# Six column tiles of two projections computed as three fp32r products in place of one fp32 product

## The chip, the cores and the metric

The kernel runs on one core of a Trainium2 chip. The metric is the device time of one execution in microseconds, here as the median of several executions. TensorE multiplies matrices, VectorE and ScalarE work on elements, GpSimd (POOL) builds masks, and SyncE (SP) issues the loads.

## The reference

Two blocks run one after the other on 256 tokens of width 1024: the first has a conformer branch, a two-way state-space branch and experts, the second has linear and windowed attention and a product-key layer. 16 tokens are put ahead in the first, so its matrices have T = 272 columns. The part that matters here is its beginning:

```
u = rms_norm(h, w_norm_mix)                       # 272 x 1024
proj = einsum('btd,dk->btk', u, w_in)
conf_a, conf_g = proj[..., :1024], proj[..., 1024:2048]
xbc, z, dt, gates = further columns of proj
c = conf_a * sigmoid(conf_g)
c = depthwise_conv(c, w_conf_dw, b_conf_dw)       # 31 taps
xbc = silu(depthwise_conv(xbc, w_ssm_conv, b))    # 7 taps
y = bidir_ssd(xbc, dt, ...)                       # state-space scans
```

All of it is float32.

## The kernel before

Activations lie transposed, 128 channels on the partitions and 272 tokens along a row. A **tile** is one product of 128 columns of a weight matrix with all of u: eight matmuls of 128x128 by 128x272 into one of two PSUM banks, used in turn. `plan_mixer` (L183) lists the tiles in the order of their execution: 24 of xbc and one of dt, then 16 of a and g in pairs (a0 a1, g0 g1, a2 a3, g2 g3 and so on), 32 of z and gate in a loop over 16 pairs of heads, and then the output projections ("conf", "ssm", "out"). Weights come in units of 1 MB that hold two tiles, through a ring of four slots; every second unit belongs to w_ada, whose products (`ada_products`, L619) TensorE makes behind each second tile of a and g. SP issues the load of a unit when the unit four places earlier has been used (`tiled`, or `ada_done`).

The order on each engine is written out by hand, with semaphores between them.

- TensorE, `proj(t)` (L579): waits for the weights and for the evacuation of tile t-2, and makes the eight products in fp32 (L598). For the output projections it makes three groups of eight fp32r products instead (L610, L615): upper weights by upper input, upper weights by lower input, lower weights by upper input. In the stage of a and g (loop at L721, index i) transposes of x (`turn_x`) come behind tiles 6 to 11 and the first decay rows behind tile 12.
- ScalarE: `evacuate(t)` (L787) copies a bank out; `store_x` (L817) copies the transposes out; `gate_sigmoid(half)` (L812) makes the tanh of four tiles of g, the first half behind tile 7. `round_weights(n)` (L780) rounds one weight tile (128x1024) to fp32r into one of two buffers. It waits for the unit's load and, from the third on, until the part before has been used (`hi_used`, `w_lo`). Its loop over a and g is at L876.
- VectorE: two kinds of depthwise convolution, by 7 and by 31 taps, each step being one tap for four tiles; `lower_weights(n)` (L405) subtracts the upper part from the weights in place. Ahead of the pair loop it makes the whole 7-tap convolution, then 13 steps (CONV_BEFORE) of the 31-tap one, whose first step waits for the tanh (L372), then `scale_x(0)` and the first two products of decay and cb (`weigh`, L391). The other steps are spread over the pair loop.

The input for the three products of the output projections is split by ScalarE and VectorE in the same way.

Of the kernel before, what the change touches and what calls it, by code (L numbers as in the profile page):

```python
# [15 lines left out]
P = 128  # L16
F32 = mybir.dt.float32
F32R = mybir.dt.float32r
U32 = mybir.dt.uint32
ACT = mybir.ActivationFunctionType  # L20
ALU = mybir.AluOpType
# [3 lines left out]
KT = D // P  # L25
SEQ = 256
META = 16
T = META + SEQ
# [11 lines left out]
IT = INNER // P  # L40
# [182 lines left out]
def mixer(nc, s):  # L223
# [10 lines left out]
             "a", "summed", "upper", "sums", "cs2", "turned", "cs", "conv", "xsilu", "cb", "cb_out", "xt", "xt_out", "clean", "sig",  # L234
             "c", "ada", "ada_out", "ada_sent", "ada_t", "xd", "row", "hsq", "router", "relu", "exped", "weighted", "pair", "y_out", "zsilu",
             "y_mid", "squared", "y_sum", "conf", "centred", "centred2", "scaled", "silu", "gates", "ystd", "merged",
             "w_hi", "w_lo", "hi_used", "y_hi", "y_lo", "c_hi", "c_lo", "m_hi", "m_lo")
    (init, masks, squared0, sum0, std0, normed, tiled, evac_a, evac_d, neg, exp, w_out, log_out, aexp,
     a_ready, summed, upper, sums, cs2_ready, turned, cs_ready, conv_done, xsilu, cb, cb_out, xt, xt_out, clean, sig_done,
     c_ready, ada_done, ada_out, ada_sent, ada_t, xd_ready, row, hsq, router, relued, exped, weighted, pair_done, y_out, z_done,  # L240
     y_mid, squared, y_sum, conf_done, centred, centred2, scaled, silus, gates_done, ystd, merged_step,
     w_hi, w_lo, hi_used, y_hi, y_lo, c_hi, c_lo, m_hi, m_lo) = (
        s.sem(f"mix_{k}") for k in names)
    h_in, small_in = [s.sem(f"mix_h_in{q}") for q in range(2)], s.sem("mix_small_in")
    by_act = pos["var", 0] + 1
# [11 lines left out]
    first_pair_tile = pos["z", 0]  # L257

    parts, parts_of = [], {}
    for t, (kind, _, unit, c) in enumerate(tiles):  # L260
        if kind in ("conf", "ssm", "out"):
            parts_of[t] = []
            for k0 in range(0, IT if kind == "ssm" else KT, KT):
                parts_of[t].append(len(parts))
                parts.append((unit, k0, c))
# [3 lines left out]
        return w.view(unit, slots)[:, k0:k0 + KT, c:c + P]  # L269

    def upper_part(n):
        return s.w_hi[:, n % 2, :].rearrange("p (k c) -> p k c", k=KT)

    square_rows = s.xbc[:, :, :].rearrange("p k t -> p (k t)")[:, 0:KT * T].rearrange("p (k t) -> p k t", k=KT)
    lngrid = s.cpad[:, :, 0:T]
# [7 lines left out]
    with nc.Block() as block:  # L283
# [58 lines left out]
        def _(dve):  # L342
# [21 lines left out]
            def conv_ssm(ms):  # L364
                dve.wait_ge(evac_a, pos["x", ms[-1]] + 1)
                for _ in convolve(s.xpad, s.xbc, ms, s.col("ssm_w"), s.col("ssm_b"), SSM_TAPS, conv_done):
                    pass

            def conv_conf():
                for half in range(2):  # L370
                    ms = range(4 * half, 4 * half + 4)
                    dve.wait_ge(sig_done, half + 1)  # L372
                    if half == 0:

                        dve.tensor_scalar(s.col("conf_w"), s.col("conf_w"), 0.5, None, ALU.mult)
                    part = s.cpad[:, 4 * half:4 * half + 4, CONF_PAD:CONF_PAD + T]
                    link(dve.scalar_tensor_tensor(part, s.conf[:, 4 * half:4 * half + 4, :], 1.0, part, ALU.add, ALU.mult))
                    yield
                    yield from convolve(s.cpad, s.conf, list(ms), s.col("conf_w"), s.col("conf_b"), CONF_TAPS, conf_done)
# [97 lines left out]
                last.then_inc(cb_out, 1)  # L477
            conv_ssm([8, 9, 10, 11])
            conv_ssm([12, 13, 14, 15])
            conv = conv_conf()  # L480
            for _ in range(CONV_BEFORE):
                next(conv, None)
            dve.wait_ge(xt_out, 12)
            scale_x(0)
# [93 lines left out]
        def _(pe):  # L578
            def proj(t):  # L579
                kind, m, unit, c = tiles[t]  # L580
                if unit is not None:
                    wt = w.wait(pe, unit)
                if t >= 2:
                    pe.wait_ge(*evac[t - 2])
                bank = ps[:, t % 2, :]
                if kind == "dt":
                    for j, (t0, n) in enumerate(TT):
                        for k in range(KT):
                            last = pe.matmul(bank[0:n, j * 64:j * 64 + 64], s.u[:, k, t0:t0 + n], wt[:, k, :],
                                             start=k == 0, stop=k == KT - 1)  # L590
                elif kind in ("sum", "var"):
                    pe.wait_ge(*((conf_done, KT) if kind == "sum" else (centred2, 1)))
                    src = s.conf if kind == "sum" else lngrid
                    for k in range(KT):
                        last = pe.matmul(bank[:, 0:T], s.ones[:, :], src[:, k, :], start=k == 0, stop=k == KT - 1)
                elif t not in parts_of:
                    for k in range(KT):
                        last = pe.matmul(bank[:, 0:T], wt[:, k, c:c + P], s.u[:, k, :], start=k == 0, stop=k == KT - 1)  # L598
                else:

                    hi, hi_sem, lo, lo_sem = {"conf": (s.conf_hi, c_hi, s.conf_lo, c_lo), "ssm": (s.y_hi, y_hi, s.y_lo, y_lo),
                                              "out": (s.m_hi, m_hi, s.u_lo, m_lo)}[kind]
                    for n in parts_of[t]:
                        k0 = parts[n][1]
                        pe.wait_ge(w_hi, n + 1)
                        for src, sem in ((hi, hi_sem), (lo, lo_sem)):
                            for k in range(KT):
                                if m == 0:
                                    pe.wait_ge(sem, k0 + k + 1)
                                last = pe.matmul(bank[:, 0:T], upper_part(n)[:, k, :], src[:, k0 + k, :],  # L610
                                                 start=src is hi and k0 + k == 0, stop=False)
                        last.then_inc(hi_used, 1)
                        pe.wait_ge(w_lo, n + 1)
                        for k in range(KT):
                            last = pe.matmul(bank[:, 0:T], weights_of(n, s.t1_lower)[:, k, :], hi[:, k0 + k, :],  # L615
                                             start=False, stop=n == parts_of[t][-1] and k == KT - 1)
                last.then_inc(tiled, 1)
# [161 lines left out]
        def _(act):  # L779
# [86 lines left out]
            for t in range(pos["dt", 0] + 1, pos["a", 0]):  # L866
# [7 lines left out]
                if t == pos["x", 15]:  # L874
                    x_silu(0, 16)
            for i, t in enumerate(range(pos["a", 0], first_pair_tile)):  # L876
                evacuate(t)
                if i == 3:
                    x_silu(8, 24)
                if 6 <= i < 12:  # L880
                    store_x(2 * i - 12)
                    store_x(2 * i - 11)
                if i == 7:
                    gate_sigmoid(0)
                if i == 13:
                    act.wait_ge(cs_ready, 1)
                    act.wait_ge(clean, 1)
                    decays(0)
                if i == 14:
                    decays(1)  # L890
            gate_sigmoid(1)
            for p in range(PAIRS):
                t = pair_tiles(p)
                if p + 1 < PAIRS:
                    decays(2 * p + 2)
                evacuate(t[0])
                if p == 14:
                    act.wait_ge(centred, 1)
                    act.activation(lngrid, s.conf[:, :, :], ACT.Square).then_inc(centred2, 1)
                if p + 1 < PAIRS:  # L900
                    decays(2 * p + 3)
                else:

                    act.wait_ge(pair_done, PAIRS)
                    for n in range(2):
                        round_weights(n)
                    for k in range(KT):
                        act.wait_ge(scaled, k + 1)
                        act.activation(s.conf[:, k, :], s.conf[:, k, :], ACT.Silu, bias=s.col("ln_b")[:, k:k + 1]).then_inc(silus, 1)
                        act.wait_ge(silus, k + 1)  # L910
                        act.activation(s.conf_hi[:, k, :], s.conf[:, k, :], ACT.Copy).then_inc(c_hi, 1)
                evacuate(t[1])
                squares(WEIGHED.get(p - 1, ()))
                if p == 13:
                    evacuate(pos["sum", 0])
                if p == 14:
                    evacuate(pos["var", 0])
# [1383 lines left out]
def build_program(nc, d, out):  # L2301
    s = Core()
    s.nc, s.d, s.out = nc, d, out
    with ExitStack() as whole:
# [57 lines left out]
        with ExitStack() as stage:  # L2362
            sb = opener(stage)
            with ExitStack() as inner:


                sb2 = opener(inner)
                sb2("cb_parts", [P, GROUPS, SCAN_ALL])
                flat = sb2("xpad_parts", [P, XT * (T + 2 * SSM_PAD)], F32R)
                at = 2 * SLOT - GROUPS * SCAN_ALL  # L2370
                s.conf_hi = flat[:, at:at + KT * T].rearrange("p (k t) -> p k t", k=KT)
                s.m_hi, s.conf_lo = sb2("gate_parts", [P, 2 * KT, T], F32R), sb2("conf_parts", [P, KT, T], F32R)
                s.y_lo = sb2("xbc_parts", [P, XT, T], F32R)

            s.cb, s.xpad = sb("cb", [P, GROUPS, SCAN_ALL]), sb("xpad", [P, XT, T + 2 * SSM_PAD])
# [4 lines left out]
            flat = s.ring_parts[:, 2:4, :].rearrange("p q n -> p (q n)")  # L2380
            s.y_hi = flat[:, 0:IT * T].rearrange("p (k t) -> p k t", k=IT)
            s.w_hi = flat[:, IT * T:IT * T + 2 * KT * P].rearrange("p (b n) -> p b n", b=2)
            flat = ring[:, 2:4, :].rearrange("p q n -> p (q n)")
            s.zs = flat[:, 0:IT * T].rearrange("p (k t) -> p k t", k=IT)
            decay = flat[:, IT * T:IT * T + DECAYS * SCAN_ALL]
# [124 lines left out]
```

## Time and profile before

| | |
|---|---|
| time, median of 3 executions | 2513.68 us (2512.99 to 2517.57) |
| profiled execution, its own time | 2511.89 us |
| its span | 2509.8 us |
| TensorE busy | 2355.4 us (94%) |
| VectorE busy | 1193.3 us (48%) |
| ScalarE busy | 714.9 us (28%) |
| HBM traffic over the span | 269 GB/s |

The profile is of one execution. PE is TensorE, PEld its weight loads, DVE VectorE, ACT ScalarE. Times in timelines count from the span's start; a row of a timeline is a run of like instructions, with its start, its length to the last end, and their number. Matmuls overlap, so the distance from start to start tells more than the durations. An fp32 matmul stands in the trace as two records.

### The profile page before, as it was taken

To read this page: it belongs to the slowest core of one execution; us is meant where nothing else is said; L and a number is where in the kernel's file an instruction comes from. 1 tells how busy PE (TensorE), PEld (TensorE's weight loads), DVE (VectorE), ACT (ScalarE), POOL (GpSimd) and SP (SyncE) were. 2 spreads that over 40 slices of the span, in tenths; PEclk is the share of its full clock that TensorE was granted. 3 is DMA by queue.
4 is the path that set the end of the run, shared out by engine and by line. 5 is a ranking of instruction groups with operands and counts; after the bars stand their busy time and mean duration, and the time that the engine had idled before them with its cause. 6 is when DMAs were issued, how large, how long until landed. Compare 5 with 4: busy or idle time off the path is not lost. (4 is left out here: it accounts for less than half of the span.)

```text
span 2509.8 us, 34901 instructions
## 1 busy us (share of the span) xinstructions
PE 2355.4 (94%) x14193; PEld 1578.7 (63%) x14193; DVE 1193.3 (48%) x2438; ACT 714.9 (28%) x1261; POOL 22.5 (1%) x38
## 2 busy tenths in 40 slices
PE   8999999989998998889898879999999999999998
PEld 6787778963222222222222237889999999888887
DVE  5667985631111111111111125248887776788887
ACT  2125566420000000000000012324454444455554
POOL 1000000000000000000000000000000000000000
PEclk9999999989999999999999989899999999999999
DMA  5365555748999999999999981314775555787775
GB/s 167 113 218 169 170 170 172 250 181 344 429 427 428 428 427 428 427 428 428 427 428 428 427 334 63 122 68 151 224 224 181 174 176 179 250 242 243 241 242 162
DMA packets 205423, 677.07 MB, mean 270 GB/s; under 512 B 15072, under 2 KB 137200, under 8 KB 180336
## 3 DMA queue, kind: packets, MB, share of 16 engines
q1 hardware_dynamic: 205296, 675.30, 72.9%
q8 instruction: 89, 1.46, 0.2%
q14 instruction: 38, 0.31, 0.0%
HBM read 657.40 MB, written 17.83 MB: 269 GB/s over the span
## 5 line engine op out<-in xcount | busy, mean ns | idle before, releaser
L1078 PE MATMUL ps<-ring,tokens 128*34 128x512 f32 x1248 | 273.6, 593 | 16.6 <-DMA ring<-in_w_up 16.6
L598 PE MATMUL ps<-u,ring 128*128 128x272 f32 x1120 | 267.8, 395 | 3.0 <-DVE ring L422 2.9
L1256 DVE TENSOR_TENSOR first_room<-first_room,ps 98x512 f32<-98x512 f32 x32 | 21.8, 682 | 503.7 <-PE ps L1078 503.7
L2113 PE MATMUL ps<-m_hi,row_hi 128*128 128x256 f32 x1024 | 256.4, 288 | 0.8 <-ACT peer_s L2179 0.8
L2113 PE MATMUL ps<-m_lo,row_hi 128*128 128x256 f32 x1024 | 250.7, 283 | 0.0
L598 PEld LDWEIGHTS ps<-u,ring 128*128 128x128 f32 x1120 | 209.2, 190 | 49.6 <-issue 7.2
L1078 PE MATMUL ps<-extra_early,tokens 128*34 128x512 f32 x752 | 195.9, 672 | 16.1 <-DMA extra_early<-in_w_gate 12.1
L1078 PEld LDWEIGHTS ps<-ring,tokens 128*34 128x34 f32 x1248 | 72.3, 112 | 214.9 <-issue 184.7
L1095 PE MATMUL ps<-ring,first_room 128*34 128x512 f32 x768 | 179.6, 614 | 25.6 <-DVE first_room L1260 22.9
L2113 PEld LDWEIGHTS ps<-m_hi,row_hi 128*128 128x128 f32 x1024 | 195.7, 191 | 1.6 <-issue 1.0
L2113 PEld LDWEIGHTS ps<-m_lo,row_hi 128*128 128x128 f32 x1024 | 196.1, 191 | 0.0
L1945 DVE TENSOR_TENSOR row_lo<-u,row_hi 128x1024 fp32r<-128x1024 f32 x128 | 156.7, 1224 | 54.3 <-ACT row_hi L2200 53.9
L1945 DVE TENSOR_TENSOR row_lo<-rows,row_hi 128x1024 fp32r<-128x1024 f32 x128 | 156.6, 1224 | 52.1 <-ACT row_hi L2200 51.5
L1163 ACT ACTIVATE first_room<-ps 98x512 f32<-98x512 f32 x32 | 17.3, 594 | 519.2 <-PE ps L1078 519.2
L2200 ACT ACTIVATE row_hi<-u 128x1024 fp32r<-128x1024 f32 x128 | 135.3, 1057 | 85.7 <-PE ps L2126 85.7
L2200 ACT ACTIVATE row_hi<-rows 128x1024 fp32r<-128x1024 f32 x128 | 135.3, 1057 | 84.9 <-PE ps L2126 84.9
L1078 PEld LDWEIGHTS ps<-extra_early,tokens 128*34 128x34 f32 x752 | 46.7, 125 | 159.2 <-issue 125.6
L1264 DVE TENSOR_TENSOR h<-h,ps 128x272 f32<-128x272 f32 x128 | 56.0, 438 | 188.6 <-PE ps L1105 187.6
L2116 PE MATMUL ps<-m_hi,row_lo 128*128 128x256 f32 x1024 | 143.7, 283 | 0.0
L2126 PE MATMUL ps<-row_hi,act_lo 128*128 128x512 f32 x512 | 137.0, 389 | 0.7 <-DVE act_lo L1979 0.7
L2126 PE MATMUL ps<-row_hi,act_hi 128*128 128x512 f32 x512 | 136.9, 389 | 0.0
L2126 PE MATMUL ps<-row_lo,act_hi 128*128 128x512 f32 x512 | 136.8, 389 | 0.0
(419 smaller groups left out, 3171.2 us busy)
## 6 DMA issues: line engine op xcount, KB each, us to landing
ring<-in_w_down SPq DMA_DIRECT2D x48, 2048.0 KB, 22.5
ring<-in_w_up SPq DMA_DIRECT2D x47, 2048.0 KB, 24.5
extra_early<-in_w_gate SPq DMA_DIRECT2D x31, 2048.0 KB, 19.6
ring<-in_w_gate SPq DMA_DIRECT2D x31, 2048.0 KB, 24.7
ring<-in_w_in SPq DMA_DIRECT2D x36, 1024.0 KB, 5.5
extra_early<-in_w_up SPq DMA_DIRECT2D x16, 2048.0 KB, 25.7
extra_early<-in_w_down SPq DMA_DIRECT2D x16, 2048.0 KB, 25.5
rows<-in_peer_u SPq DMA_DIRECT2D x64, 512.0 KB, 3.7
```

Of the source, the lines that this page charges most:

```text
L598: last = pe.matmul(bank[:, 0:T], wt[:, k, c:c + P], s.u[:, k, :], start=k == 0, stop=k == KT - 1)
L1078: last = pe.matmul(s.ps[HALF * j:HALF * j + CAP, 2 * c + u % 2, :], s.tokens[:, 2 * (u // 2) + k, :], rows[k][:, 1024 * c + 512 * j:1024 * ...
L1095: last = pe.matmul(s.ps[HALF * half:HALF * half + CAP, 5, :], s.hidden_t[:, c, q, HALF * j:HALF * j + CAP], wd[q // 2][:, 1024 * (q % 2) + ...
L1163: act.activation(s.silu[:, c, :], s.ps[0:PAIR, 2 * c, :], ACT.Silu).then_inc(silu, 1)
L1256: dve.tensor_tensor(s.hidden[:, c, :], s.silu[:, c, :], s.ps[0:PAIR, 2 * c + 1, :], ALU.mult)\
L1264: dve.tensor_tensor(s.h[:, m, :], s.h[:, m, :], s.ps[:, 6 + m % 2, 0:T], ALU.add).then_inc(added, 1)
L1945: dve.tensor_tensor(s.row_lo[:, i % 2, :], s.rows[i % ROWS], s.row_hi[:, i % 2, :].bitcast(F32), ALU.subtract).then_inc(lo_done, 1)
L2113: pe.matmul(out, hi[:, P * k:P * k + P], m[:, k, :], start=k == 0 and m is s.m2_hi, stop=False)
L2116: last = pe.matmul(out, lo[:, P * k:P * k + P], s.m2_hi[:, k, :], start=False, stop=k == KT - 1)
L2126: last = pe.matmul(s.ps[:, 4 + 2 * q + half, :], a[:, j % 2, P * q:P * q + P], v[:, 512 * half:512 * half + 512], start=j == 0 and sem is ...
L2200: act.activation(s.row_hi[:, i % 2, :], s.rows[i % ROWS], ACT.Copy).then_inc(hi_done, 1)
```

## The change

Tiles 6 to 11 of the 16 of a and g (g2, g3, a4, a5, g4, g5) are made as three groups of eight fp32r products. ScalarE rounds u (128x2176) ahead of the evacuation of tile 2, and each of the six weight tiles ahead of the evacuation two tiles earlier. VectorE makes the lower part of u and of the first three weight tiles between the two convolutions, and of the other three between steps of the 31-tap convolution. The new parts lie in memory that holds z, and half of the gates, later; the weights' lower parts are made in place. The parts of the output projections count from six on.

```diff
     parts, parts_of = [], {}
+    mid = range(pos["a", 0] + 6, pos["a", 0] + 12)
     for t, (kind, _, unit, c) in enumerate(tiles):
-        if kind in ("conf", "ssm", "out"):
+        if t in mid or kind in ("conf", "ssm", "out"):
...
     def upper_part(n):
-        return s.w_hi[:, n % 2, :].rearrange("p (k c) -> p k c", k=KT)
+        return (s.w_hi_mid if n < len(mid) else s.w_hi)[:, n % 2, :].rearrange("p (k c) -> p k c", k=KT)
...
             conv_ssm([12, 13, 14, 15])
+            dve.wait_ge(u_hi, 1)
+            dve.tensor_tensor(s.u_lo_mid[:, :, :], s.u[:, :, :], s.u_hi_mid[:, :, :].bitcast(F32), ALU.subtract).then_inc(u_lo, 1)
+            for n in range(3):
+                lower_weights(n)
             conv = conv_conf()
-            for _ in range(CONV_BEFORE):
+            for i in range(CONV_BEFORE):
+                if i % 2 == 1 and 3 + i // 2 < len(mid):
+                    lower_weights(3 + i // 2)
                 next(conv, None)
...
                     hi, hi_sem, lo, lo_sem = {"conf": (s.conf_hi, c_hi, s.conf_lo, c_lo), "ssm": (s.y_hi, y_hi, s.y_lo, y_lo),
-                                              "out": (s.m_hi, m_hi, s.u_lo, m_lo)}[kind]
+                                              "out": (s.m_hi, m_hi, s.u_lo, m_lo)}.get(kind, (s.u_hi_mid, u_hi, s.u_lo_mid, u_lo))
+                    if t == mid[0]:
+                        pe.wait_ge(u_lo, 1)
...
             for i, t in enumerate(range(pos["a", 0], first_pair_tile)):
+                if t == mid[0] - 4:
+                    act.activation(s.u_hi_mid[:, :, :], s.u[:, :, :], ACT.Copy).then_inc(u_hi, 1)
+                if t + 2 in mid:
+                    round_weights(parts_of[t + 2][0])
                 evacuate(t)
...
-                    for n in range(2):
+                    for n in range(len(mid), len(mid) + 2):
                         round_weights(n)
```

## Rows read from the trace of the kernel before

**Rows 1.** The page: its span, and TensorE's busy time, share of the span and instructions.

```profile
span 2509.8 us, 34901 instructions
...
PE 2355.4 (94%) x14193; PEld 1578.7 (63%) x14193; DVE 1193.3 (48%) x2438; ACT 714.9 (28%) x1261; POOL 22.5 (1%) x38
```

**Rows 2.** Windows: length, busy PE, PEld, DVE, ACT, POOL, clock, DMA share, GB/s.

```profile
150.00:200.00 50.00, 50.00 (x600) 40.73 (x598) 24.56 (x54) 19.34 (x40) 0.00 (x0) 1.00 0.68 212
200.00:400.00 200.00, 195.25 (x1953) 142.97 (x1950) 161.12 (x329) 112.26 (x267) 0.00 (x0) 1.00 0.55 170
600.00:1400.00 800.00, 717.21 (x2996) 218.76 (x2996) 86.33 (x178) 26.71 (x50) 5.38 (x13) 0.93 1.00 424
```

**Rows 3.** Timeline of TensorE, stage of a and g: start, length, instructions.

```profile
151.74 3.93 PE L598 MATMUL ps<-u,ring 128*128 128x272 f32 x16
155.51 1.04 PE L667 MATMUL ps<-ident,xbc 128*128 128x128 f32 x8
156.38 3.83 PE L598 MATMUL ps<-u,ring 128*128 128x272 f32 x16
160.15 1.07 PE L630 MATMUL ps<-ring,c_act 128*1 128x64 f32 x64
...
162.08 3.83 PE L598 MATMUL ps<-u,ring 128*128 128x272 f32 x16
...
180.62 1.07 PE L630 MATMUL ps<-ring,c_act 128*1 128x64 f32 x64
```

**Rows 4.** Timeline of TensorE, output projections of conf and ssm.

```profile
430.88 1.16 PE L610 MATMUL ps<-xpad_parts,ring_parts 128*128 128x272 f32 x8
...
433.88 1.16 PE L610 MATMUL ps<-xpad_parts,ring_parts 128*128 128x272 f32 x8
...
448.84 1.27 PE L615 MATMUL ps<-ring_parts 128*128 128x272 f32 x8 [0.79 <-DVE ring_parts L407]
```

**Rows 5.** Timeline of TensorE, last output projection.

```profile
500.53 1.28 PE L610 MATMUL ps<-gate_parts,ring_parts 128*128 128x272 f32 x8
501.65 1.17 PE L610 MATMUL ps<-u_lo,ring_parts 128*128 128x272 f32 x8
...
503.66 0.63 PE L765 MATMUL ps<-ones,conf 128*128 128x1 f32 x6
```

**Rows 6.** Timeline of ScalarE, stage of a and g.

```profile
138.64 0.40 ACT L805 ACTIVATE conf<-ps 128x272 f32<-128x272 f32 x1 [4.47 <-PE ps L598]
...
162.81 1.11 ACT L814 ACTIVATE conf<-conf 128x1088 f32<-128x1088 f32 x1
```

**Rows 7.** Groups of 400 to 525 us by line: busy, mean ns, idle before.

```profile
L407 DVE TENSOR_TENSOR ring_parts<-ring,ring_parts 128x1024 fp32r<-128x1024 f32 x32 | 39.0, 1220 | 6.3 <-ACT ring_parts L785 6.2
L785 ACT ACTIVATE ring_parts<-ring 128x1024 fp32r<-128x1024 f32 x32 | 33.8, 1058 | 41.2 <-PE ps L610 35.8 <-DVE ring_parts L407 3.4 <-issue 1.9
```

**Rows 8.** SP's issues, and the loads' size and median time to landing (125 to 205).

```profile
142.30 0.37 SPq L118 DMA_DIRECT2D ring<-in_w_in  x1
...
150.84 0.37 SPq L118 DMA_DIRECT2D ring<-in_w_in  x1
...
ring<-in_w_ada SPq DMA_DIRECT2D x9, 1024.0 KB, 8.4
ring<-in_w_in SPq DMA_DIRECT2D x8, 1024.0 KB, 5.5
```

**Rows 9.** Timeline of VectorE, stage of a and g.

```profile
132.16 10.11 DVE L354 SCALAR_TENSOR_TENSOR xbc<-xpad,small,xbc 128x272 f32<-128x272 f32 x24
163.96 0.29 DVE L375 TENSOR_SCALAR small<-small 128x248 f32<-128x248 f32 x1 [21.69 <-ACT conf L814]
...
165.49 1.41 DVE L351 TENSOR_SCALAR conf<-cpad,small 128x272 f32<-128x272 f32 x4
166.82 18.23 DVE L354 SCALAR_TENSOR_TENSOR conf<-cpad,small,conf 128x272 f32<-128x272 f32 x44
...
195.15 1.29 DVE L393 TENSOR_TENSOR ring<-ring,cb 128x1088 f32<-128x1088 f32 x1 [9.16 <-ACT ring L835]
```

More of the change, by code:

```diff
@@ L236, in mixer @@
              "y_mid", "squared", "y_sum", "conf", "centred", "centred2", "scaled", "silu", "gates", "ystd", "merged",
-             "w_hi", "w_lo", "hi_used", "y_hi", "y_lo", "c_hi", "c_lo", "m_hi", "m_lo")
+             "w_hi", "w_lo", "hi_used", "y_hi", "y_lo", "c_hi", "c_lo", "m_hi", "m_lo", "u_hi", "u_lo")
     (init, masks, squared0, sum0, std0, normed, tiled, evac_a, evac_d, neg, exp, w_out, log_out, aexp,
@@ L241, in mixer @@
      y_mid, squared, y_sum, conf_done, centred, centred2, scaled, silus, gates_done, ystd, merged_step,
-     w_hi, w_lo, hi_used, y_hi, y_lo, c_hi, c_lo, m_hi, m_lo) = (
+     w_hi, w_lo, hi_used, y_hi, y_lo, c_hi, c_lo, m_hi, m_lo, u_hi, u_lo) = (
         s.sem(f"mix_{k}") for k in names)
@@ L607, in proj @@
                             for k in range(KT):
-                                if m == 0:
+                                if m == 0 and t not in mid:
                                     pe.wait_ge(sem, k0 + k + 1)
@@ L2372, in build_program @@
                 s.m_hi, s.conf_lo = sb2("gate_parts", [P, 2 * KT, T], F32R), sb2("conf_parts", [P, KT, T], F32R)
+                flat = s.m_hi[:, :, :].rearrange("p k t -> p (k t)")
+                s.w_hi_mid = flat[:, KT * T:KT * T + 2 * KT * P].rearrange("p (b n) -> p b n", b=2)
                 s.y_lo = sb2("xbc_parts", [P, XT, T], F32R)
@@ L2382, in build_program @@
             s.w_hi = flat[:, IT * T:IT * T + 2 * KT * P].rearrange("p (b n) -> p b n", b=2)
+            s.u_hi_mid, s.u_lo_mid = s.y_hi[:, 0:KT, :], s.y_hi[:, KT:IT, :]
             flat = ring[:, 2:4, :].rearrange("p q n -> p (q n)")
```

## The prediction, made before the changed kernel ran

> **What bounds the kernel now.** I read the page first, then the windows, then the timelines of each engine around the change. The page gives the span, the engines' shares and the profiled time: TensorE is busy 94% of the span [rows 1]. The page's chain that ended last covers only a third of the span, its end in the second block, so for the stretch of the change I read the windows and timelines instead. From 150 to 200 us, where a and g are projected, TensorE is busy for all 50 us at full clock and VectorE for 24.6 us; in the pair loop behind (200 to 400) TensorE is busy 195 of 200 us, VectorE 161; in the experts' stretch (600 to 1400) the DMA share is 1.00 and TensorE is not what sets the pace [rows 2]. So at the change TensorE sets the time. What I look for is the length of a tile on TensorE, and whether the new waits can make TensorE idle.
>
> **How an earlier end arrives at the end.** There is no clock in the program that starts anything by itself: SP's loads wait for TensorE's tiles, so those of the experts, too, are issued some microseconds earlier if the mixer is done earlier, and their number is the same. I let the gain of this stage through at full value. The cover for the other view (it is lost in the DMA-bound stretch) is a rival below.
>
> **Removed: six fp32 tiles.** Tiles 6 to 11 of the sixteen (g2, g3, a4, a5, g4, g5) are eight fp32 products each. The trace shows two records for each product, x16 for a tile. The first tile takes 155.51-151.74 = 3.77 us from its start to the start of what follows, the next 160.15-156.38 = 3.77. Between tiles lie transposes (156.38-155.51 = 0.87 us, three times ahead of tile 11) or products with w_ada and transposes (162.08-160.15 = 1.93, twice); the products behind tile 11 start at 180.62 [rows 3]. So the six take 180.62-151.74-3x0.87-2x1.93 = 22.41 us.
>
> **Added on TensorE: six tiles of 24 fp32r products.** The same form of tile (128x272, three groups of eight) runs in the later stages of this kernel. In the middle of a stretch of nothing else a group starts 1.00 us after the last one and a tile takes 433.88-430.88 = 3.00 us [rows 4]. Behind small fp32 products the first group takes 1.12 us, and the tile 503.66-500.53 = 3.13 us [rows 5]. Each of the six tiles has small fp32 products ahead of it (transposes, or those with w_ada), so I take 3.13: 6 x 3.13 = 18.78 us. Gain on TensorE: 22.41-18.78 = 3.63 us; with 3.00 us it would be 4.41.
>
> One fp32 record lasts 3.77/16 = 0.236 us and one fp32r product 3.00/24 = 0.125 us for the same 272 columns, so an fp32 record is worth nearly two fp32r products, and a tile is 32 against 24. If the fp32r products were held by their columns alone, they would take 0.118 us each and the tile 2.83 us: that is the second rival below.
> The Trainium skill (FP8 and Floating Point Precision, section TensorE Precision Notes) says that true FP32 makes four passes through the array. By that rule alone three products would take three quarters of the fp32 tile; the trace agrees only nearly, with 3.00 us for 2.83 [rows 4].
>
> **Added on ScalarE.** (1) Rounding u, 128x2176, ahead of the evacuation of tile 2. ScalarE is idle 4.47 us before that evacuation (138.64) [rows 6]; at the 1.06 us of a 128x1024 rounding [rows 7] the new one takes about 2.2 us, so it is hidden; without that cover it would only delay the evacuation, for which tile 4 waits. (2) Six roundings of a weight tile, 1.06 us each, ahead of the evacuations of tiles 4 to 9. These evacuations are queued behind them, and TensorE's tile t+2 waits for evacuation t; also queued are the stores of transposed x and the tanh that lets VectorE start the conformer's convolution. The rounding waits for its weight unit (DMA) and, from the third, for the last use of the buffer.
>
> I worked these out in order. The unit of tiles 6 and 7 is issued at 142.30; such a load lands after 5.5 us [rows 8], so the rounding ends at 142.30+5.5+1.06 = 148.9; tile 4's evacuation (0.40 us) ends at 149.3, and tile 6 waits for it at 151.74: 2.4 us of cover. The unit of tiles 8 and 9 is issued at 150.84, rounded at 156.3 to 157.4; evacuation 6 ends at 157.8 and the two stores of 512 columns behind it at 158.9 (an estimate, 0.55 us each beside 0.40 for 272 columns); tile 8 starts at 151.74+2x3.13+0.87+1.93 = 160.80 (0.87 for transposes, 162.08-160.15 = 1.93 for w_ada and transposes): 3.0 us of cover. The third pair repeats it. The transposes between 159.87 and 160.8 need the first of the stores, at 158.4. No stall; cost 0.
>
> **Added on VectorE.** The lower part of u (128x2176; nearest row: 1.29 us for 1088, so 2.6) and three lower weight parts at 1.22 us [rows 7] lie in an idle stretch of 21.7 us from 142.27 (132.16+10.11) to 163.96 [rows 9]. 2.6+3x1.22 = 6.3 us, so the total is hidden. But their waits matter: the third waits for the rounding at 157.4, is done at 158.7, and its user, tile 8's third group, comes at 160.80+2.12 = 162.9 (2.12 is 1.12 and 1.00). Then three lower parts (3.66 us) lie between steps of the convolution, after the tanh. The tanh began at 162.81 [rows 6]; with TensorE 2x(3.77-3.13) = 1.3 us ahead by then it starts at 161.5, and VectorE's first step at 162.7. From there 1.53 us (165.49-163.96) to the end of the product, 1.22 for the fourth lower part: 165.5; tile 9's third group comes at 151.74+3x3.13+2x0.87+1.93+2.12 = 166.9. A step of the convolution takes 166.82-165.49 = 1.33 us at first and then 18.23/11 = 1.66, so the fifth is done at 165.5+1.33+1.66+1.22 = 169.7 (wanted at 172.0), the sixth at 169.7+2x1.66+1.22 = 174.2 (wanted at 176.0). The margins are 1.4, 2.3 and 1.8 us: cost 0, though this is the thinnest cover of the change. Every us by which the first is exceeded is a us on TensorE.
>
> Behind it VectorE's scaling of x, the products of decay and cb, and all of the pair loop are queued. VectorE is done with its 13 steps at 162.7+(166.82+18.23-163.96)+3.66 = 187.5, and with the scaling behind them a microsecond later; the first decay from ScalarE comes at 195.15-3.6 = 191.5 [rows 9]. Of 9.16 us idle some 3 are left: cost 0. Its work in the pair loop is unchanged.
>
> **Added waits on TensorE.** Those on w_hi and w_lo are the same as in the later stages, and in the 3.00 us they are paid already. One of them there ended late, by 0.79 us [rows 4]; one such stall in six tiles is the bound that I take from it: 0 to 0.8, value 0. Later parts count from six instead of nought and keep their buffer by parity: no change.
>
> **SP, POOL.** No DMA is added; SP's waits are for the same tiles, which end earlier. POOL: nothing.
>
> **Sum.** -3.6 us. The profiled execution was 2511.89 us, 2.09 over its span of 2509.8, and 1.79 under the median of 2513.68; after the change such an execution would be 2508.3, and the median 2513.68-3.6 = 2510.1 us (-0.14%). About 0.2% (5.0 us) is what a measurement of this kernel can tell from no change, so I forecast a small gain that hardly shows.
>
> **Rivals.** (1) Forecast, gain 3.0 to 4.6 us, around 2510.1: chance 0.60. (2) The fp32r groups run close to three quarters of the fp32 time: gain 22.41/4 = 5.6 us, 2508.1. For it: the columns alone, 24 for 32. Against: the tile of [rows 4] took 3.00 us and not 2.83. Chance 0.12; some more falls beyond 5.0 by the scatter of the runs. (3) A lower part comes late: the tanh is later than I reckon, since ScalarE carries two roundings ahead of it. 1 to 3 us of stalls give 2511.1 to 2513: chance 0.14. (4) The gain is absorbed on its way, in the DMA-bound stretch or by a clock that falls elsewhere: 2513.7, chance 0.09. (5) Slower: ScalarE stands in a rounding until the weights are there, with the evacuation behind it, at three landings. If a load landed after 8.4 us, as the w_ada units do [rows 8], the rounding of tile 6 would end at 151.8 and the evacuation at 152.2 (0.4 us lost), and the next two pairs would lose about 1.3 us each (the second transpose waits for the store, then the fourth lower part is late): 3.0 us, near no gain. From there each us of landing costs three: it decides against the change by over 0.2% from 8.4+(8.6-3.0)/3 = 10.3 us; at 11 us it would give 2513.7-3.6+3.0+3x2.6 = 2520.9. The trace shows 5.5. Chance 0.05.
>
> **Range and chances.** The lower end takes in rival 2 and a little scatter, 2507.8; the upper one rivals 3 and 4, 2513.9. Faster by over 0.2%: 0.12 and the scatter's share, 0.18; slower 0.05; within 0.2% 0.77.
>
> **What would show it.** In the profile after: six tiles of three groups between 151 and 178 us, 3.1 us each; the products with w_ada behind tile 11 start at 177.0 instead of 180.62; no idle of TensorE there for ScalarE or VectorE; VectorE idle ahead of the first decay product 3 us instead of 9.2; the pair loop of the same length; and the same 3.6 us at the start of the experts. It would be wrong by a tile above 3.3 us, idle of TensorE before a third group, or later stages that take back the difference.

## The result, and the profile after

The changed kernel takes 2507.8 us (median of 13 executions, 2506.06 to 2509.06), the kernel before, in as many executions beside it, 2512.17 us (2510.72 to 2517.57). The ratio is 0.998, with a 95% interval of 0.9973 to 0.9988. It isn't the quotient of the two medians (0.9983) but lies at that of the means (0.9980), so the gain is 4.4 us by the medians and 5.0 us by the means. The forecast was 2510.1 us with a range of 2507.8 to 2513.9, so the time came out at the very edge of the range, and the gain, told as hardly visible, stands clear of no change.

The page of the changed kernel, its first lines (compare [rows 1]):

```profile
span 2505.9 us, 35019 instructions
...
PE 2356.9 (94%) x14241; PEld 1581.3 (63%) x14241; DVE 1202.2 (48%) x2445; ACT 722.3 (29%) x1268; POOL 22.5 (1%) x38
```

The span is 3.9 us shorter (2509.8 before). The 48 records more on TensorE are 6x24 for 6x16; VectorE is busy 8.9 us more and ScalarE 7.4, and the end comes sooner all the same. TensorE's busy time doesn't show the gain: it is 1.5 us higher over the span, because in the experts' stretch, where DMA sets the pace, TensorE was busy for 1054.06 of 1162.41 us, for 1049.23 of 1162.37 before. The timeline of TensorE answers to [rows 3]; L619 is the line of the first two groups of a tile, L624 that of the third:

```profile
151.55 2.28 PE L619 MATMUL ps<-ring_parts,gate_parts 128*128 128x272 f32 x16
153.66 1.17 PE L624 MATMUL ps<-ring_parts 128*128 128x272 f32 x8
154.67 1.04 PE L676 MATMUL ps<-ident,xbc 128*128 128x128 f32 x8
155.46 2.25 PE L619 MATMUL ps<-ring_parts,gate_parts 128*128 128x272 f32 x16
157.55 1.17 PE L624 MATMUL ps<-ring_parts 128*128 128x272 f32 x8
158.64 1.07 PE L639 MATMUL ps<-ring,c_act 128*1 128x64 f32 x64
159.65 1.09 PE L676 MATMUL ps<-ident,xbc 128*128 128x128 f32 x8
160.50 2.25 PE L619 MATMUL ps<-ring_parts,gate_parts 128*128 128x272 f32 x16
...
176.50 1.07 PE L639 MATMUL ps<-ring,c_act 128*1 128x64 f32 x64
177.50 1.04 PE L676 MATMUL ps<-ident,xbc 128*16 128x128 f32 x8
178.38 3.83 PE L605 MATMUL ps<-u,ring 128*128 128x272 f32 x16
```

No row carries an idle time in brackets: TensorE waits for nothing there. The first tile takes 154.67-151.55 = 3.12 us, the second 3.18, where 3.13 was forecast. The whole stretch from the first of the six tiles to the products behind the last takes 176.50-151.55 = 24.95 us for 28.88 before: 3.93 us saved.

ScalarE's timeline shows the roundings (L794) and what stands behind them:

```profile
147.53 1.06 ACT L794 ACTIVATE gate_parts<-ring 128x1024 fp32r<-128x1024 f32 x1 [3.11 <-DMA ring<-in_w_in]
148.50 0.38 ACT L806 ACTIVATE cpad<-ps 128x272 f32<-128x272 f32 x1
...
156.06 1.06 ACT L794 ACTIVATE gate_parts<-ring 128x1024 fp32r<-128x1024 f32 x1 [5.01 <-DMA ring<-in_w_in]
...
161.31 1.11 ACT L823 ACTIVATE conf<-conf 128x1088 f32<-128x1088 f32 x1
```

The first rounding waits for the load and ends at 148.6 (forecast 148.9), that of tile 8 at 157.1 (157.4), and the tanh begins at 161.31 (161.5). VectorE, to be read beside [rows 9]; L408 is a lower weight part, L482 that of u:

```profile
141.98 2.42 DVE L482 TENSOR_TENSOR ring_parts<-u,ring_parts 128x2176 fp32r<-128x2176 f32 x1
148.62 2.46 DVE L408 TENSOR_TENSOR ring_parts<-ring,gate_parts 128x1024 fp32r<-128x1024 f32 x2 [4.22 <-ACT gate_parts L794]
157.16 1.23 DVE L408 TENSOR_TENSOR ring_parts<-ring,gate_parts 128x1024 fp32r<-128x1024 f32 x1 [6.08 <-ACT gate_parts L794]
...
163.99 1.23 DVE L408 TENSOR_TENSOR ring_parts<-ring,gate_parts 128x1024 fp32r<-128x1024 f32 x1
...
191.01 1.29 DVE L394 TENSOR_TENSOR ring<-ring,cb 128x1088 f32<-128x1088 f32 x1 [3.12 <-ACT ring L844]
```

The fourth lower part is done at 165.2 and wanted at 166.5, the start of tile 9's third group: 1.3 us of cover (1.4 forecast). The other two have 2.2 and 1.7 us (2.3 and 1.8 forecast). Ahead of the first decay product 3.12 us of idle are left of 9.16 (3 forecast).

Behind the stage the difference is carried to the end, within 0.3 us: the pair loop's first scan products start at 196.82 us for 200.95, the output projections at 401.69 for 405.83, the experts at 550.97 for 554.83, and the product-key stretch at 1713.38 for 1717.20, which is 4.13, 4.14, 3.86 and 3.82 us sooner (of these 0.19 us were there before the first changed tile, at 151.55 for 151.74). The rows between which the stage is measured from here on, from the w_ada products behind tile 5 to the first scan products, are, before and after:

```profile
150.73 1.07 PE L630 MATMUL ps<-ring,c_act 128*1 128x64 f32 x64
...
200.95 2.55 PE L688 MATMUL ps<-ring,xbc 128*64 128x272 f32 x24 [0.91 <-DVE modrow L488]
```

```profile
150.54 1.07 PE L639 MATMUL ps<-ring,c_act 128*1 128x64 f32 x64
...
196.82 2.55 PE L697 MATMUL ps<-ring,xbc 128*64 128x272 f32 x24 [0.90 <-DVE modrow L495]
```

### The profile page after: what moved, and what is told of

It is laid out like the page before. It is cut to its first block and busy times, and to the rows that moved or that the text cites. A ratio compares the mean times of both kernels' runs of the same rounds, so it can differ in the third digit from the quotient of the medians.

```text
span 2505.9 us, 35019 instructions
## 1 busy us (share of the span) xinstructions
PE 2356.9 (94%) x14241; PEld 1581.3 (63%) x14241; DVE 1202.2 (48%) x2445; ACT 722.3 (29%) x1268; POOL 22.5 (1%) x38
## 5 line engine op out<-in xcount | busy, mean ns | idle before, releaser
L605 PE MATMUL ps<-u,ring 128*128 128x272 f32 x1024 | 244.7, 395 | 3.0 <-DVE ring L423 2.9
L605 PEld LDWEIGHTS ps<-u,ring 128*128 128x128 f32 x1024 | 191.5, 190 | 46.1 <-issue 7.2
```

## The experiments

The expectation of each run was written before it ran. Experiments 1 to 4, then 5, 7 and the first version of 8, then 6 and the second version of 8 each have executions of the kernel before beside them, on three chips; its median there was 2513.28, 2512.5 and 2512.93 us. Each experiment has one profile, and the stage is read from it.

**1. The change again.** No edit.

> The changed kernel once more, beside the kernel before on the same chip. Theory (the gain is what TensorE saves in the six tiles, 3.9 us from the start of the first to the end of the last in the traces, and it passes through): 3.9 us under the kernel before, ratio 0.9984. Rival (something behind the stage gives another half microsecond or more, so that the medians differ by 4.4): ratio 0.9982 or less with the start of the product-key stretch earlier by more than 3.9 us.

2508.9 us beside 2513.28, ratio 0.9981 (0.9972 to 0.9990); the span 2505.5. From the start of the w_ada products behind tile 5 to the first scan products, a stretch that holds all of the change, it takes 46.26 us; it is 46.28 in the first profile of the changed kernel and 50.22 in that of the kernel before. So the stage gives 3.94 to 3.96 us, in two profiles of the change alike. The medians of the two comparisons differ by 4.4 us both times, but their intervals reach from 2.5 to 7 us, so whether there is another 0.4 us or more outside the stage isn't shown. The product-key stretch starts at 1712.66, 4.5 us before that of the kernel before, so by the letter both signs of the rival are there; but 0.48 of the 4.5 us lie ahead of the stage (150.25 for 150.73), and single profiles scatter by some 2 us (experiment 3).

**2. The new work alone.**

```diff
-                elif t not in parts_of:
+                elif t not in parts_of or t in mid:
+                    if t == mid[0]:
+                        pe.wait_ge(u_lo, 1)
+                    if t in mid:
+                        pe.wait_ge(w_hi, parts_of[t][0] + 1)
                     for k in range(KT):
+                        if k == 5 and t in mid:
+                            pe.wait_ge(w_lo, parts_of[t][0] + 1)
                         last = pe.matmul(bank[:, 0:T], wt[:, k, c:c + P], s.u[:, k, :], start=k == 0, stop=k == KT - 1)
+                        if k == 4 and t in mid:
+                            last.then_inc(hi_used, 1)
...
+                out = upper_part(n) if n < len(mid) else weights_of(n, s.t1_lower)
-                dve.tensor_tensor(weights_of(n, s.t1_lower), weights_of(n), upper_part(n).bitcast(F32), ALU.subtract).then_inc(w_lo, 1)
+                dve.tensor_tensor(out, weights_of(n), upper_part(n).bitcast(F32), ALU.subtract).then_inc(w_lo, 1)
```

> All the new work of ScalarE and VectorE and all the new waits, but TensorE makes the six tiles as eight fp32 products again. (The lower weight parts are written to the buffer of the upper ones, not in place, and used by nobody; the result is as before.) Theory (the new work is hidden in full): the time of the kernel before within 0.5 us, ratio 1.000, six tiles of 3.7 us, TensorE without idle from 151 to 181 us. Rival (the new work costs TensorE something, which the fp32r tiles more than earn back): slower than the kernel before by 1 to 3 us.

2513.41 us beside 2513.28, ratio 1.0002 (0.9994 to 1.0011). Its timeline of TensorE in the stage:

```profile
151.48 3.93 PE L612 MATMUL ps<-u,ring 128*128 128x272 f32 x16
155.25 1.04 PE L685 MATMUL ps<-ident,xbc 128*128 128x128 f32 x8
...
180.37 1.07 PE L648 MATMUL ps<-ring,c_act 128*1 128x64 f32 x64
```

The tiles take 3.77 us as before, and the stage 50.21 us for 50.22. The seven operations on VectorE, the seven on ScalarE and the waits cost nothing at TensorE's old pace; at the new one the timeline of the changed kernel, without an idle time in the six tiles, says the same. The gain is TensorE's.

**3. Eight tiles.**

```diff
-    mid = range(pos["a", 0] + 6, pos["a", 0] + 12)
+    mid = range(pos["a", 0] + 6, pos["a", 0] + 14)
```

> Eight tiles instead of six (a6 and a7 too); their lower parts in front of the seventh and ninth step behind the tanh. Theory (0.65 us a tile, and VectorE still has 3.1 us of idle ahead of the first decay product): 1.3 us more gain, 5.2 us under the kernel before, ratio 0.9979; the idle of VectorE ahead of the first decay product falls from 3.12 to about 3.12-2x1.2-1.3, that is none, perhaps 0.6 us late. Rival (VectorE is already the bound at the entry of the pair loop): no more than the six tiles, 3.9 us.

2508.02 us beside 2513.28, ratio 0.9978 (0.9969 to 0.9986). The stage takes 44.95 us, 1.31 less than with six tiles, as forecast. VectorE has no idle left ahead of the first decay product and is some 0.4 us late there (0.6 expected), which costs nothing yet. But the profile's span is 2506.8, 1.3 us longer than in the run of the change beside it. Its stage began 1.24 us later (at 151.49 for 150.25, and between 150.08 and 151.68 over all profiles), and the stretch from the output projections to the experts took 150.27 us for 149.02. Where TensorE's clock stood in the router's part of that stretch differs; windows of both (length, busy PE, PEld, DVE, ACT, POOL, granted clock, DMA share, GB/s), first the six tiles:

```profile
520.00:535.00 15.00, 8.56 (x60) 7.51 (x59) 9.50 (x30) 5.57 (x9) 1.85 (x2) 0.78 0.73 313
535.00:545.00 10.00, 6.36 (x24) 5.66 (x25) 9.11 (x22) 0.80 (x2) 0.00 (x0) 0.50 0.00 1
545.00:552.00 7.00, 5.72 (x40) 4.61 (x41) 0.64 (x2) 3.68 (x7) 0.41 (x1) 0.97 0.01 2
```

and with eight tiles:

```profile
520.00:535.00 15.00, 9.59 (x61) 8.51 (x60) 8.67 (x27) 5.68 (x9) 1.85 (x2) 0.73 0.73 310
535.00:545.00 10.00, 5.32 (x19) 4.63 (x20) 9.01 (x26) 0.40 (x1) 0.00 (x0) 0.50 0.01 2
545.00:552.00 7.00, 5.71 (x39) 5.35 (x39) 1.67 (x2) 3.94 (x8) 0.41 (x1) 0.87 0.00 0
```

With TensorE idle in part there, its clock is at 0.50 for the middle window and for part of the others (0.78 and 0.97 with six tiles, 0.73 and 0.87 with eight), and how much of its work falls under it differs from run to run. That this makes the whole difference isn't shown. Over the eleven profiles of this study, except that of GpSimd, the stretch took 148.8 to 150.7 us, with no order by the kernel: eight tiles have 150.27, and the kernel before with late loads (experiment 7) 150.73. The six profiles of experiments 5 to 8, which come from two other chips, all have 150.0 or more, so the chip may have a part in it. It is scatter of about 2 us on a profile's span, more than the 1.3 us that the last two tiles make. The executions' medians put eight tiles 0.9 us below six (1.3 expected), with intervals that overlap.

**4. Ten tiles with GpSimd.**

```diff
-    mid = range(pos["a", 0] + 6, pos["a", 0] + 12)
+    mid = range(pos["a", 0] + 6, pos["a", 0] + 16)
...
+            pool.wait_ge(w_lo, 6)
+            for n in range(6, len(mid)):
+                pool.wait_ge(w_hi, n + 1)
+                pool.tensor_tensor(weights_of(n, s.t1_lower), weights_of(n), upper_part(n).bitcast(F32), ALU.subtract).then_inc(w_lo, 1)
...
-                if i % 2 == 1 and 3 + i // 2 < len(mid):
+                if i % 2 == 1 and 3 + i // 2 < 6:
...
```

> All ten tiles from the sixth on (g2 to g7), the lower parts of the last four made by GpSimd, which is idle. Theory (0.65 us a tile, VectorE spared): 2.6 us more, 6.5 us under the kernel before, ratio 0.9974, if one subtraction of 128x1024 takes GpSimd under 3 us. Rival (GpSimd is slow at it, so that TensorE waits for w_lo in each of the four tiles): with 5 us a subtraction, stalls of 1 to 2 us in each, slower than the six tiles by 2 us or more.

2521.1 us beside 2513.28, ratio 1.0025 (1.0016 to 1.0035): slower than before the change. Three of its ten executions took 2516 to 2517 us, the others 2521 to 2523; the profile is of one of these. The timelines of GpSimd, VectorE and TensorE:

```profile
174.29 15.75 POOL L309 TENSOR_TENSOR ring_parts<-ring,gate_parts 128x1024 fp32r<-128x1024 f32 x1 [53.81 <-ACT gate_parts L799]
...
196.87 2.38 POOL L309 TENSOR_TENSOR ring_parts<-ring,gate_parts 128x1024 fp32r<-128x1024 f32 x1 [2.17 <-ACT gate_parts L799]
...
173.60 13.30 DVE L359 SCALAR_TENSOR_TENSOR conf<-cpad,small,conf 128x272 f32<-128x272 f32 x32
186.80 1.04 DVE L391 TENSOR_TENSOR xbc<-xpad,dt 128x384 f32<-128x384 f32 x2
...
190.09 2.18 PE L629 MATMUL ps<-ring_parts 128*128 128x272 f32 x8 [9.62 <-POOL ring_parts L309]
```

The same subtraction took 2.4 us on GpSimd three times, with VectorE idle, and 15.75 us the first time, when VectorE ran one instruction after another with two inputs from SBUF (those of L359 read the padded input and the sum so far). It ended at 190.04, 2.2 us after VectorE's last one (187.84). VectorE lost nothing: its 32 instructions took 13.30 us here and 13.28 in the changed kernel. The single subtraction's own time was under the 3 us of the theory, and the rival's stall of 1 to 2 us a tile is not what happened either: one stall of 9.62 us took more than everything. The stage is 9.8 us longer than the changed kernel's (56.06 for 46.26). The pair loop is 2.8 us longer (207.77 for 204.97), with a granted clock of 0.83 from 200 to 220 us, where it begins; in the changed kernel it is 1.00 from 190 to 210.

The Trainium skill (SBUF — State Buffer, section SBUF: two separate sides) says that VectorE and GpSimd share a pair of ports by an exclusive lock, held for an instruction, among others where a VectorE instruction has two SBUF inputs. The trace agrees with a lock between the two (15.75 us for 2.4, with VectorE at its pace), and its times read as if GpSimd had got no turn between some thirty instructions of VectorE. The long subtraction was also GpSimd's first in the program; that a first one is slow for another reason isn't excluded by a run.

**5. A late lower part.**

```diff
             for i in range(CONV_BEFORE):
+                if i == 1:
+                    for _ in range(2):
+                        link(dve.tensor_tensor(s.gates[:, 0:KT, :], s.u[:, :, :], s.u[:, :, :], ALU.add))
```

> The changed kernel with two more additions of 128x2176 on VectorE (4.8 us, written to memory that is not in use) ahead of the fourth lower weight part. Theory (its cover is 1.3 us: done at 165.2, wanted by TensorE at 166.5; each us over it is a us on TensorE): the third group of tile 9 waits 3.5 us, the stage ends 3.5 us later, and of the 3.9 us gained 0.4 are left; ratio 0.9998. Rival (TensorE's later tiles catch up, or VectorE's 13 steps end too late and cost more at the entry of the pair loop): a loss of under 2.5 us, or of over 4.5.

2514.4 us beside 2512.5, ratio 1.0009 (0.9999 to 1.0018): the gain is gone. TensorE's timeline:

```profile
170.02 2.01 PE L627 MATMUL ps<-ring_parts 128*128 128x272 f32 x8 [3.55 <-DVE ring_parts L408]
171.96 1.86 PE L642 MATMUL ps<-ring,c_act 128*1 128x64 f32 x64
173.75 1.09 PE L679 MATMUL ps<-ident,xbc 128*128 128x128 f32 x8
```

and windows of the same kernel:

```profile
166.00:170.00 4.00, 0.47 (x4) 0.24 (x2) 3.93 (x4) 0.40 (x1) 0.00 (x0) 1.00 0.05 14
170.00:173.00 3.00, 2.98 (x52) 2.73 (x56) 3.00 (x9) 1.46 (x2) 0.00 (x0) 0.54 0.00 0
```

The stall is 3.55 us, as expected to 0.05. But the stage is 5.34 us longer than the changed kernel's (51.60 for 46.26). Behind the stall the clock is granted at half (0.54 over the window, the level of 1.2 GHz): the third group takes 171.96-170.02 = 1.94 us from start to start, where the changed kernel has 158.64-157.55 = 1.09, and the w_ada products take 173.75-171.96 = 1.79 for 159.65-158.64 = 1.01. These are 1.63 of the 1.8 us beyond the stall. The rival's loss of over 4.5 us came, but not by its path: VectorE still had 3.53 us of idle ahead of the first decay product.

**6. One addition instead of two.**

```diff
             for i in range(CONV_BEFORE):
+                if i == 1:
+                    for _ in range(1):
+                        link(dve.tensor_tensor(s.gates[:, 0:KT, :], s.u[:, :, :], s.u[:, :, :], ALU.add))
```

> The changed kernel with one additional addition of 128x2176 on VectorE (2.4 us) ahead of the fourth lower part, where two made TensorE stand for 3.55 us and then run a group and the w_ada products at half clock. Theory (a stall costs itself; the rest of the 5.3 us lost with two was the clock that fell): TensorE waits 2.4-1.3 = 1.1 us at the third group of tile 9, the granted clock stays 1.00, and the stage is longer than the changed kernel's by 1.1 us and nothing more; ratio to the kernel before 0.9985. Rival (the extra 1.8 us belong to VectorE's lateness and not to the clock): half of them here, 2 us lost in all.

2511.3 us beside 2512.93, ratio 0.9994 (0.9985 to 1.0003). The stage takes 47.62 us, 1.36 more than the changed kernel:

```profile
167.67 1.26 PE L627 MATMUL ps<-ring_parts 128*128 128x272 f32 x8 [1.09 <-DVE ring_parts L408]
168.86 1.07 PE L642 MATMUL ps<-ring,c_act 128*1 128x64 f32 x64
```

The stall is 1.09 us and nothing behind it runs slowly (1.07 for the w_ada products' row, 1.86 with two additions). The granted clock is 1.00 from 166 to 174 us. So the cover of 1.3 us is real, this stall costs itself and 0.3 us for starting again, and most of what experiment 5 lost beyond its stall was the clock; the rival's loss of 2 us did not come. By the medians the gain is 2.8 us smaller (1.6 for 4.4), by the stage 1.4. The other 1.4 us aren't found: the span of this profile (2509.8) holds a stretch from the projections to the experts of 150.70 us, at the slow end of the scatter.

**7. A late landing, in the changed kernel and in the one before.** The same edit in both:

```diff
...
+            slow = [tiles[pos["a", 0] + j][2] for j in (6, 8, 10)]
             for i in range(len(w.units)):
+                if i in slow:
+                    sp.wait_ge(*w.freed[i - RING])
+                    if slow.index(i):
+                        sp.wait_ge(extra_in, 16 * slow.index(i))
+                    sp.dma_start(s.gates[:, 0:KT, 0:HALF_UNIT], w.units[i][0]).then_inc(extra_in, 16)
                 w.load(sp, i)
...
```

> The changed kernel with one more load of 1 MB (to memory that is not in use) issued ahead of each of the three units of the six tiles, so that these land some 2.9 us later (8.4 us after the issue). Theory of the prediction (ScalarE stands in the rounding and the evacuation behind it): about 3.0 us lost, near the time of the kernel before, with TensorE waiting ahead of tile 6, at a transpose and at the third group of tile 9. Rival (the cover is larger than that): under 1 us lost.

> The kernel before with the same three additional loads. Theory (its TensorE wants the units 1.5 us or more after they land, and no rounding stands ahead of an evacuation): no change, ratio 1.000. Rival (the landing itself is what costs): a loss as in the changed kernel.

The changed kernel took 2511.07 us beside 2512.5, ratio 0.9993 (0.9984 to 1.0003), the kernel before with the same loads 2513.39, ratio 1.0004 (0.9994 to 1.0013). The stage is 48.91 us for 46.26 in the changed kernel, 2.65 lost, and 50.52 for 50.22 in the kernel before, 0.3 lost: there TensorE waits 0.24 us for the first late unit, where no wait was expected. The median time to landing of w_in's units is 9.0 us instead of 5.5 (140 to 185 us). ScalarE and TensorE of the changed kernel with late loads:

```profile
152.74 1.06 ACT L801 ACTIVATE gate_parts<-ring 128x1024 fp32r<-128x1024 f32 x1 [7.19 <-DMA ring<-in_w_in]
...
154.19 2.25 PE L626 MATMUL ps<-ring_parts,gate_parts 128*128 128x272 f32 x16 [1.44 <-ACT cpad L815]
...
163.74 0.63 PE L683 MATMUL ps<-ident,xbc 128*128 128x128 f32 x4 [0.83 <-ACT xpad L839]
```

These are the mechanism and two of its three places: TensorE waits for an evacuation that is queued behind a rounding that waits for the weights, and later for a store in the same queue. At the third place, tile 9's third group, the cover was just used up: the lower part was done at 170.08, and the group started at 170.14. The formula of the prediction, 3.0 us at a landing of 8.4 and three for each further us, would have given 4.8 at 9.0; 2.65 were measured, so the change is sturdier against late weights than I made it. By the medians it lost 2.9 us of its 4.4, and it isn't clear of the kernel before any more.

**8. Ten tiles with VectorE, with 13 and with 11 steps ahead of the pair loop.**

```diff
-    mid = range(pos["a", 0] + 6, pos["a", 0] + 12)
+    mid = range(pos["a", 0] + 6, pos["a", 0] + 16)
...
+            lower_weights(9)
             dve.wait_ge(xt_out, 12)
             scale_x(0)
```

and in the second

```diff
-CONV_BEFORE, CONV_A_LOOP = 13, 2
+CONV_BEFORE, CONV_A_LOOP = 11, 2
...
+            lower_weights(8)
+            lower_weights(9)
             dve.wait_ge(xt_out, 12)
```

> All ten tiles from the sixth on with all lower parts on VectorE (the tenth behind the 13 steps). Theory (VectorE's idle of 3.1 us ahead of the first decay product is used up by 4 x 1.2 us and by TensorE's being ahead by 2.6 us): VectorE reaches the first decay product about 3 us after it could begin, the loop's first scan products wait, and the gain over the six tiles is under 1 us, 3.9 to 4.9 us under the kernel before. Rival (the entry of the pair loop has other slack): the 6.5 us that ten tiles save.

> All ten tiles from the sixth on with the lower parts on VectorE, and 11 steps of the 31-tap convolution ahead of the pair loop instead of 13 (the two others go to the pair loop's places). Theory (with ten tiles VectorE was late at the entry by about what the last two tiles saved; two steps are 3.3 us, and the pair loop has room for them): from the start of the products with w_ada behind tile 5 to the first scan products 46.3-4x0.65 = 43.7 us instead of 45.1, and 6.3 to 6.5 us under the kernel before, ratio 0.9975. Rival (the steps put off make the pair loop or the sum behind it later): no more than with 13 steps, ratio 0.9981.

With 13 steps 2508.01 us beside 2512.5, ratio 0.9981 (0.9971 to 0.9990), with 11 steps 2508.01 beside 2512.93, ratio 0.9981 (0.9972 to 0.9990): no more than the six tiles. The stages take 45.06 and 44.39 us, 1.2 and 1.9 less than with six tiles, where 2.6 were saved on TensorE. With 13 steps VectorE reaches the first decay product at 192.11, 2.7 us after ScalarE has it ready (3 expected). With 11 steps VectorE is in time, yet the loop's first scan products still wait:

```profile
192.66 1.29 DVE L394 TENSOR_TENSOR ring<-ring,cb 128x1088 f32<-128x1088 f32 x1 [1.89 <-ACT ring L846]
...
194.70 2.55 PE L699 MATMUL ps<-ring,xbc 128*64 128x272 f32 x24 [1.67 <-DVE modrow L497]
```

VectorE waits for ScalarE's second decay. From 183.90 to 192.63 us ScalarE works without a pause. Its decays stand between the evacuations of the last tiles, and the tiles behind them are now 0.65 us shorter each: by the trace the entry of the pair loop hangs on ScalarE's queue then, and part of the last tiles' gain goes into that wait (1.67 us for 0.90); an order without it wasn't tried. The scatter outside the stage (the stretch from the projections to the experts took 150.14 and 150.42 us in their profiles) is larger than the rest. No version was shown to beat the changed kernel; eight tiles have the lowest ratio, by less than its interval.

## Why the prediction was right or wrong

- **Where the time is made** (TensorE bounds the stage, the new work is hidden): right, shown by experiment 2 (ratio 1.0002, stage 50.21 us for 50.22) and by the changed kernel's timeline, which has no idle time of TensorE in the six tiles.
- **The tile**: 3.13 us forecast, 3.09 to 3.19 measured (3.09 to 3.12 where transposes follow, 3.18 and 3.19 where w_ada products do). The rival of three quarters, 2.83 us, is out. The rows of 3.00 us without small products between them, with 3.13 behind such products, were the right pair to read.
- **Removed against added**: mis-sized by 0.3 us, as the change of the gaps was put at nothing without a reason. The forecast was 3.63 us and the stage gave 3.93. Of the difference 0.07 us is the tiles (18.85 us in sum for 18.78), against it; the other 0.37 is the gaps, which I had kept as in the kernel before. An fp32r tile starts sooner behind transposes than an fp32 tile does. The gap of transposes alone is 155.46-154.67 = 0.79 us for 0.87, that of w_ada and transposes 160.50-158.64 = 1.86 for 1.93. What differs is the tile behind the gap and not the one ahead of it: from the w_ada products behind tile 11 to tile 12, which is fp32 in both kernels, it is 178.38-176.50 = 1.88 us, and in the kernel before 182.51-180.62 = 1.89.

```profile
182.51 3.83 PE L598 MATMUL ps<-u,ring 128*128 128x272 f32 x16
```

- **Passing through**: right; the rival that the gain is absorbed on its way is out. Without what lay ahead of the stage, 3.63 us of it are there at 1713 us in the first profile of the changed kernel (3.82-0.19) and 4.06 in the second (4.54-0.48).
- **Covers**: the rounding, the lower parts and the idle ahead of the decay product came within 0.3 us of the forecast. VectorE's lower part of u took 2.42 us for 2.6 forecast, ScalarE's rounding of u 2.01 for 2.2. The thinnest cover, forecast at 1.4 us, is 1.3; experiments 5 and 6 use it up and find the stall to 0.05 us. "Every us by which it is exceeded is a us on TensorE" was wrong for a long stall: at 3.55 us the clock fell and the stage lost 5.34.
- **The slower rival** (weights that land late): the mechanism is shown, its price was too high, 2.65 us where its formula gives 4.8.
- **The sum and its base: the step that failed.** 2513.68 us was the median of three executions with 4.6 us between them; thirteen executions give 2512.17. 1.5 of the 2.3 us between forecast and result are this base, the other 0.8 are the gain (4.4 by the medians for 3.6; 0.3 of it the gaps, the rest, 0.4 to 0.5, not found in any profile and within the interval). A profiled execution 1.79 us under this median stood in the prediction's own sum, and the median was kept as the base. The range's lower end was drawn from the second rival with "a little scatter", 0.3 us, although the three executions shown allowed far more. The claim that such a gain hardly shows failed with it. It rested on 0.2% (5.0 us) as the least that a measurement can tell, a figure for which no row was read: with thirteen executions each the interval is 0.9973 to 0.9988, 1.9 us to either side, and clear of 1; the second comparison (0.9972 to 0.9990) is too.

## What to carry to other kernels

In this kernel, where TensorE is the bound, an fp32 product of 272 columns made as three fp32r products (the product of the two lower parts is left out) is a sixth (3.13 for 3.77 us) to a fifth (3.00) cheaper, not a quarter, and the price is best read from a tile with the same neighbours, gaps included. Work that makes this possible is free only with its queue: list for each new instruction what it waits for and what stands behind it, and take the difference between the wanted and the finished time as the cover. For a gain of a few us in 2500, give the forecast as a difference, and let the range of the absolute time carry the scatter of the few executions that the base rests on.

## What the runs showed of the hardware that was not expected

- A stall of TensorE of 3.55 us brought the granted clock to half behind it (0.50 from 172 to 173 us) and cost 5.34 us in all; behind those of 1.09 and 1.44 us it stayed at 1.00. Behind the stall of 9.62 us it was 0.50 too (190 to 193 us).
- GpSimd's subtraction of 128x1024 took 2.4 us alone and 15.75 us beside an unbroken run of VectorE instructions with two inputs from SBUF, while VectorE kept its pace. This is one instance, GpSimd's first subtraction.
- An fp32r tile started 0.07 to 0.08 us sooner behind transposes than an fp32 tile.
- The stretch from the output projections to the experts, where TensorE is idle in part, scattered by 1.9 us between profiles (148.8 to 150.7); in the two that were compared, the share of it at half clock differed too.
